# Four small inputs of a decoder layer built on chip from rows and own columns instead of being loaded

## The edit

Four inputs are no longer loaded whole. `FIRSTROWS` (two rows of 896 numbers) and `ENDROWS` (two rows of 640) are loaded instead, and a matmul with these rows spreads them over the 128 partitions.

- The distance table: one matmul of two rows forms t - position in a score bank; two operations of VectorE set the masked places and write the table to SBUF.
- The residual rows: eight matmuls of the own columns with the identity turn them into a `lin` bank, ScalarE copies it to `H`. The gain is multiplied into the own columns only after that.
- The spatial bias: one more matmul into the second half of the `sgu` bank, from one row; VectorE adds it in the same count of operations, from PSUM.
- The last norm's weights: one matmul into `heads` behind the first chunk of the down projection, and a copy by ScalarE.

```diff
@@ -57,12 +57,12 @@
-LIN = (["rs", "vals", "qu", "hid", "v", "m0", "m1", "pb", "pa", "o", "mk1", "mq", "mo"]
+LIN = (["rows", "rs", "vals", "qu", "hid", "v", "m0", "m1", "pb", "pa", "o", "mk1", "mq", "mo"]
        + [f"gu{n}" for n in range(GU)] + ["dn"])
...
          "m1", "pb", "pa", "h00", "h01", "mq", "x", "xo0", "xo1", "h10", "h11"] + [f"gu{n}" for n in range(GU)])
-SCORE = ["kc", "vc"] + [f"t{n}" for n in range(4)] + ["mem", "t4", "t5", "t6", "t7", "cmp", "rsm", "mk0", "ss0", "mv1", "xs", "ss1", "ss2"]
+SCORE = ["kc", "vc", "dist"] + [f"t{n}" for n in range(4)] + ["mem", "t4", "t5", "t6", "t7", "cmp", "rsm", "mk0", "ss0", "mv1", "xs", "ss1", "ss2"]
@@ -70,7 +70,7 @@
 _cols = [("gmem", KT), ("gq", KT), ("gf", KT), ("bm", 2 * KT), ("lng", 4), ("slope", 8), ("islope", 4),
-         ("valid", 1), ("gw", KT * 24), ("pe", 32), ("w2k", P), ("w2v", HD), ("ident", P), ("fold", P), ("tab", T),
+         ("valid", 1), ("gw", KT * 24), ("pe", 32), ("w2k", P), ("w2v", HD), ("ident", P), ("fold", P),
          ("tabc", P), ("wst", 4 * OWN), ("tri", OWN)]
...
@@ -362,6 +368,7 @@
             sp.dma_start(CST[:, 0:NCOL], cst[:, 0:NCOL]).then_inc(cst_loaded, 16)
+            sp.dma_start(FIRSTROWS[:, :], rows).then_inc(rows_loaded, 16)
             load(3)
@@ -376,14 +383,10 @@
             load(14)
-            sp.dma_start(H[:, :], xo).then_inc(h_loaded, 16)
-            sp.dma_start(BB[:, :, :], bsp.partition_broadcast(P)).then_inc(bsp_loaded, 16)
             for i in range(15, NCHUNK):
...
                 if i == C["gu"] + 16:
-                    for half in range(2):
-                        sp.dma_start(GF[half * OWN:(half + 1) * OWN, :],
-                                     gfin[half * T:(half + 1) * T].partition_broadcast(OWN)).then_inc(gf_loaded, 16)
+                    sp.dma_start(ENDROWS[:, :], end).then_inc(end_loaded, 16)
             sp.wait_ge(out1_ready, 1)
@@ -431,7 +434,7 @@
                 if n == 2:
-                    pool.wait_ge(gf_loaded, 32)
+                    pool.wait_ge(gf_ready, 1)
                     pool.wait_ge(h_added, 5)
@@ -473,6 +476,8 @@
             high(C["vals"])
+            act.wait_ge(own_turned, 1)
+            act.activation(H[:, :], lin("rows")[:, :], ACT.Copy).then_inc(h_ready, 1)
             act.wait_ge(rs_summed, 1)
@@ -615,6 +620,8 @@
                                ACT.Tanh, scale=0.5).then_inc(f_tanh, 1)
+            act.wait_ge(gf_spread, 1)
+            act.activation(GF[:, :], OB[:, :], ACT.Copy).then_inc(gf_ready, 1)
             h_square(2, 0)
@@ -653,7 +660,6 @@
             dve.wait_ge(xcsq_ready, 1)
-            dve.tensor_tensor(XC[:, :, :], XC[:, :, :], by_k(GMIX, KT, P), ALU.mult).then_inc(xc_ready, 1)
             step(dve.tensor_tensor(XCSQ[:, 0:4, :], XCSQ[:, 0:4, :], XCSQ[:, 4:8, :], ALU.add))
@@ -665,6 +671,8 @@
             ins.then_inc(rs_diag, 1)
+            dve.wait_ge(own_turned, 1)
+            dve.tensor_tensor(XC[:, :, :], XC[:, :, :], by_k(GMIX, KT, P), ALU.mult).then_inc(xc_ready, 1)
@@ -679,6 +687,9 @@
+            dve.wait_ge(dist_spread, 1)
+            step(dve.tensor_scalar(TAB[:, :], score("dist")[:, :], 0.0, MASKED, ALU.is_lt, ALU.mult))
+            dve.tensor_tensor(TAB[:, :], TAB[:, :], score("dist")[:, :], ALU.max).then_inc(dist_ready, 1)
             dve.wait_ge(gate_tanh, 1)
@@ -713,7 +724,7 @@
                     h = t % 2 * 4 + t // 2
-                    dve.tensor_tensor_reduce(PP[:, t % 3, :], score(f"t{t}")[:, :], cc("tab"), cc("slope", h, h + 1), 3e38,
+                    dve.tensor_tensor_reduce(PP[:, t % 3, :], score(f"t{t}")[:, :], TAB[:, :], cc("slope", h, h + 1), 3e38,
                                              ALU.add, ALU.min, MN[:, t:t + 1]).then_inc(p_max, 1)
@@ -765,13 +776,13 @@
                     dve.wait_ge(sgu_done, 1)
-                    dve.wait_ge(bsp_loaded, 16)
                     sz = UZ[:, :].rearrange("p (g t) -> p g t", g=4)
                     dve.wait_ge(u_ready, 1)
-                    dve.tensor_tensor(sz, turn("sgu")[:, 0:4 * OWN].rearrange("p (g t) -> p g t", g=4), by_k(cc("lng"), 4, OWN),
-                                      ALU.mult).then_inc(sgu_read, 1)
+                    step(dve.tensor_tensor(sz, turn("sgu")[:, 0:4 * OWN].rearrange("p (g t) -> p g t", g=4),
+                                           by_k(cc("lng"), 4, OWN), ALU.mult))
+                    dve.scalar_tensor_tensor(sz, turn("sgu")[:, 4 * OWN:T].rearrange("p (g t) -> p g t", g=4), float(D), sz,
+                                             ALU.mult, ALU.add).then_inc(sgu_read, 1)
                     dve.wait_ge(sgu_read, 1)
-                    step(dve.tensor_tensor(sz, sz, BB[:, :, :], ALU.add))
                     dve.scalar_tensor_tensor(OS[:, :, :].rearrange("p g t -> p (g t)"), UZ[:, :], 0.5, U[:, :], ALU.mult,
...
@@ -984,6 +994,13 @@
+            bank = new_lin("rows")
+            pe.wait_ge(xc_loaded, 16)
+            pe.wait_ge(cst_loaded, 16)
+            for k in range(KT):
+                ins = pe.matmul(bank[k // 4 * OWN:(k // 4 + 1) * OWN, k % 4 * P:(k % 4 + 1) * P], XOWN[k], IDENT, start=True,
+                                stop=True)
+            ins.then_inc(own_turned, 1)
             pe.wait_ge(xsum_ready, 2)
@@ -1055,6 +1072,9 @@
             first_layer(0, GFST)
+            bank = new_score("dist")
+            pe.wait_ge(rows_loaded, 16)
+            pe.matmul(bank[:, :], AT, FROM, start=True, stop=True).then_inc(dist_spread, 1)
             turns("qu")
@@ -1117,9 +1137,11 @@
                     for g in range(4):
-                        ins = pe.matmul(bank[:, g * OWN:(g + 1) * OWN], VZ[:, 0, g * P:(g + 1) * P],
+                        pe.matmul(bank[:, g * OWN:(g + 1) * OWN], VZ[:, 0, g * P:(g + 1) * P],
                                         cc("wst", g * OWN, (g + 1) * OWN), start=True, stop=True)
-                    ins.then_inc(sgu_done, 1)
+                    pe.wait_ge(rows_loaded, 16)
+                    pe.matmul(bank[:, 4 * OWN:T], ONES[0:1, :], ROWS[0:1, 0:4 * OWN], start=True,
+                              stop=True).then_inc(sgu_done, 1)
                 if t == 8:
@@ -1268,6 +1290,8 @@
                         turns(f"gu{GU - 1}")
+                        pe.wait_ge(end_loaded, 16)
+                        pe.matmul(OB[:, :], ENDROWS[:, 0:P], ENDROWS[:, P:P + T], start=True, stop=True).then_inc(gf_spread, 1)
                 else:
@@ -1362,6 +1386,8 @@
     p = np.arange(P)[:, None]
+    half = (p[0:2] == np.arange(P)[None] // OWN).astype(x.dtype)
+    end = np.concatenate([half, f["norm_final"].reshape(2, T)], axis=1)
     in_maps = []
@@ -1392,18 +1418,18 @@
         col("fold", p % OWN == np.arange(P)[None] % OWN)
-        dist = t - np.arange(T)[None]
-        col("tab", np.where(dist >= 0, dist, MASKED))
         i = np.arange(CB)
...
         col("tri", local[:, None] <= (own % P)[None])
+        pair = np.stack([np.r_[np.ones(P), -np.arange(T)], np.r_[t[:, 0], np.ones(T)]])
+        line = f["b_spatial"][0][:, own % P].reshape(1, -1)
+        line = np.concatenate([pair, np.concatenate([line, np.zeros_like(line)])], axis=1).astype(x.dtype)
         in_maps.append({"w0": w0, "wst": wst, "x0T": x0T, "xT": xT, "xcT": features(x[chunk]),
-                        "xo": np.ascontiguousarray(x[own].reshape(OWN, 2, T).transpose(1, 0, 2).reshape(P, T)), "memT": memT,
-                        "cst": cst, "bsp": np.ascontiguousarray(f["b_spatial"][0][:, own % P]),
-                        "gfin": np.ascontiguousarray(f["norm_final"])})
+                        "memT": memT,
+                        "cst": cst, "rows": line, "end": end})
     nc = bacc.Bacc("TRN2", target_bir_lowering=False, num_devices=1)
```

More of the change, by code:

```diff
@@ L101, with build @@
 SPLIT = [C["keys"], C["keys"] + 1, C["vals"], C["mk0"], C["mk1"], C["mv"], C["mv"] + 1]
-def build(nc, w0, wst, x0T, xT, xcT, xo, memT, cst, bsp, gfin, out):
+def build(nc, w0, wst, x0T, xT, xcT, memT, cst, rows, end, out):
     import concourse.bass as bass
@@ L159, in build @@
         XR = at("xr", o, [P, 2]); o += 8
-        BB = at("b_spatial", o, [P, 4, OWN]); o += 4 * OWN
         RS = at("rs", o, [P, T]); o += T
@@ L170, in build @@
         PCTD = at("cmp_probs_t", o, [P, PAIRS, P]); o += PAIRS * P
+        HV4 = at("hid_v4", o, [P, 2, 4, CB]); o += 8 * CB
+        FIRSTROWS = at("first_rows", o, [2, P + T + 4 * OWN])
+        AT, FROM, ROWS = FIRSTROWS[:, 0:P], FIRSTROWS[:, P:P + T], FIRSTROWS[:, P + T:P + T + 4 * OWN]
         VCMP = at("cmp_values", o, [P, P]); o += P
-        HV4 = at("hid_v4", o, [P, 2, 4, CB]); o += 8 * CB
         ON = at("o_nsa", o, [P, PAIRS, OWN]); o += PAIRS * OWN
-        OS = at("o_sgu", o, [P, 4, OWN]); o += 4 * OWN
+        OS = at("o_sgu", o, [P, 4, OWN]); o += 8 * OWN
         SG = at("gate_tanh", o, [P, 2 * KT, OWN]); o += 2 * KT * OWN
@@ L205, in build @@
         V = at("values", o, [P, TB, 2 * P]); o += TB * 2 * P
+        TAB = at("distance", o, [P, T]); o += T
```

(11 more changed lines are left out.)

## The program it belongs to

```python
def rmsnorm(x, g):
    return x * rsqrt(mean(x * x) + EPS) * g

def layer(x, mem):                                   # x: 512 x 1024, mem: 256 x 1024
    xn = rmsnorm(x, norm_mix)
    q, kvc, kvs, kvw, uv, g = split(xn @ w_in)
    # 8 heads of 64, 2 key groups; every score gets - slope[head] * (t - position), where position <= t
    o_nsa = g0 * attend(q, compress(kvc)) + g1 * attend(q, kvs) + g2 * attend(q, kvw)
    u, v = split(gelu(uv))
    s = tril(w_spatial) @ layernorm(v, ln_sgu) + b_spatial.T   # per chunk of 128 tokens, 4 groups
    o_sgu = u * s
    m0, m1 = split(sigmoid(xn @ w_merge + b_merge))
    h = x + (m0 * (o_nsa @ w_proj_a) + m1 * (o_sgu @ w_proj_b)) @ w_out
    h = h + softmax(rmsnorm(h, norm_mem_q) @ w_mq @ K_mem.T / sqrt(128)) @ V_mem @ w_mo
    gate, up = split(rmsnorm(h, norm_ffn) @ w_gate_up)         # 2 x 2816
    h = h + (silu(gate) * up) @ w_down
    return rmsnorm(h, norm_final)
```

## Baseline

| | before |
|---|---|
| device time, median of 3 (range) | 248.2 us (247.94 to 248.25) |
| the profiled execution: its own time | 246.6 us |
| its span, slowest of 8 cores (all cores) | 244.8 us (242.2 to 244.8) |
| TensorE (PE) busy, share of the span | 226.5 us, 93% |
| VectorE (DVE) busy | 77.9 us, 32% |
| ScalarE (ACT) busy | 69.3 us, 28% |
| GpSimd (POOL) busy | 11.6 us, 5% |
| moved by DMA | 76.97 MB, mean 314 GB/s |
| load of the constants (`cst`) | 848.0 KB |

### Its profile

How to read it: one execution, slowest core, us unless ns; L and a number is a source line. 1 busy time by engine, 2 the same in 40 slices (tenths; PEclk the granted TensorE clock), 3 DMA queues, 4 the chain that set the end, 5 groups by cost and what they waited for, 6 DMA issues and landing times.

```text
span 244.8 us, 3210 instructions; the slowest of 8 cores (242.2 to 244.8 us)
## 1 busy us (share of the span) xinstructions
PE 226.5 (93%) x1312; PEld 128.7 (53%) x1312; DVE 77.9 (32%) x170; ACT 69.3 (28%) x134; POOL 11.6 (5%) x25
## 2 busy tenths in 40 slices
PE   8879999999999999999799999889999999959671
PEld 8757889946533445754639777433333334313120
DVE  0365963500608767771362502020110110100002
ACT  5758201071424556551331312211011101100002
POOL 2000504000000100000000000000000000000002
PEclk9987989998898999999998989999889988897996
DMA  6999999999999999999999999999999999999931
GB/s 142 315 327 330 337 331 333 331 352 333 260 321 343 336 343 328 348 304 303 332 348 331 348 337 351 325 349 345 348 325 290 352 321 361 340 336 343 302 132 43
DMA packets 12670, 76.97 MB, mean 314 GB/s; under 512 B 1392, under 2 KB 1776, under 8 KB 4080
## 3 DMA queue, kind: packets, MB, share of 16 engines
q1 hardware_dynamic: 12512, 76.64, 94.9%
q10 hardware_dynamic: 144, 0.13, 0.2%
HBM read 76.51 MB, written 0.26 MB: 314 GB/s over the span
## 4 chain that ended last, share of the span: by engine, by line
PE 75%; DMA 16%; DVE 2%; issue 2%; SPq 1%; ACT 1%; POOL 1%; POOLq 0%; DVEq 0%; ACTq 0%
PE lin L928 35%; DMA w_raw<-wst 13%; DMA x_raw<-xT 3%; PE lin L1027 3%; PE lin L1052 3%; PE heads L1209 3%; PE score L1052 2%; PE score L1209 2%; PE turn L941 2%; PE lin L1006 2%; PE score L983 2%; PE score L1071 2%; PE turn L983 2%; PE turn L1079 2%; PE lin L1041 2%; PE heads L1090 2%
## 5 line engine op out<-in xcount | busy, mean ns | idle before, releaser
L928 PE MATMUL lin<-w_raw,h_turned 128*64 128x512 f32 (+1 forms) x224 | 48.2, 587 | 0.2 <-issue 0.2
L928 PEld LDWEIGHTS lin<-w_raw,h_turned 128*64 128x64 f32 x224 | 16.7, 147 | 26.6 <-issue 24.4
L928 PE MATMUL lin<-w_raw,hidden 128*64 128x512 f32 x80 | 21.0, 660 | 6.5 <-DMA w_raw<-wst 6.5
L928 PE MATMUL lin<-w_raw,xc 128*64 128x512 f32 x96 | 23.7, 627 | 0.0
L640 DVE TENSOR_TENSOR w_lo<-w_raw,w_hi 128x2048 fp32r<-128x2048 f32 x7 | 16.0, 2287 | 2.4 <-ACT w_hi L459 2.4
L928 PEld LDWEIGHTS lin<-w_raw,hidden 128*64 128x64 f32 x80 | 6.3, 147 | 19.8 <-issue 19.6
L877 DVE SCALAR_TENSOR_TENSOR ffn_tanh<-ffn_tanh,turn 128x256 f32<-128x256 f32 (+1 forms) x6 | 2.4, 399 | 42.1 <-ACT ffn_tanh L615 42.1
L459 ACT ACTIVATE w_hi<-w_raw 128x2048 fp32r<-128x2048 f32 x6 | 11.4, 1908 | 13.4 <-DMA w_raw<-wst 7.6
L449 ACT ACTIVATE tok<-lin,rq 128x512 f32<-128x512 f32 (+1 forms) x7 | 4.4, 627 | 35.3 <-PE lin L928 27.2
L825 DVE SCALAR_TENSOR_TENSOR h<-lin,h 128x256 f32<-128x256 f32 x6 | 2.3, 419 | 36.4 <-PE lin L1279 26.0
L578 ACT ACTIVATE h_sq<-h 128x256 f32<-128x256 f32 x6 | 2.4, 409 | 34.1 <-DVE h L825 34.1
(11 more groups left out here) (233 smaller groups left out, 376.8 us busy)
## 6 DMA issues: line engine op xcount, KB each, us to landing
w_raw<-wst SPq DMA_DIRECT2D x66, 1024.0 KB, 19.8
w_raw<-w SPq DMA_DIRECT2D x4, 256.0 KB, 6.5
x_raw<-xT SPq DMA_DIRECT2D x2, 512.0 KB, 10.5
mem_raw<-memT SPq DMA_DIRECT2D x1, 1024.0 KB, 10.2
w_raw<-wst SPq DMA_DIRECT2D x2, 512.0 KB, 30.1
cst<-cst SPq DMA_DIRECT2D x1, 848.0 KB, 17.7
x_raw<-xT SPq DMA_DIRECT2D x3, 256.0 KB, 6.3
xc<-xcT SPq DMA_DIRECT2D x1, 512.0 KB, 16.0
```

The lines of the kernel that those rows point to most:

```text
L928: ins = pe.matmul(dst[s * OWN:(s + 1) * OWN, 0:width], x, w[:, (2 * u + s) * width:(2 * u + s + 1) * width], start=first and u == 0, stop= ...
```

## Expected

The loads were taken to bound the kernel, TensorE close behind. 248.2 - 2.8 us for the bytes gave 245.4; with a little taken back for nearly spent slack, 245.7 us was forecast, between 244.6 and 247.3.

## Measured

Run time went up by 0.58%.

The changed kernel takes 249.44 us (median of 18 runs, 248.33 to 250.28) against 248.07 us before (18 runs). The ratio is 1.0058, with a 95% interval of 1.0032 to 1.0084: it is slower by about 1.4 us, where a gain of 2.5 us had been forecast.

What follows compares the result with a forecast made beforehand.

Steps and rivals of the forecast that it cites:

- That the loads bound the kernel: Between 204 and 220 us the DMA engines are always busy at 343 GB/s; TensorE, close behind, is busy 13.45 of 16.
- that the bytes are worth 2.8 us: Four pieces, 0.92 MB, leave the load stream; at 317 to 343 GB/s this saves 2.7 to 2.9 us.
- That the queue is never empty and every later chunk moves up: In the load queue, all 2.7 to 2.9 us saved lie on the path that sets the end.
- The cost on TensorE: Added matmuls: own rows 1.4 us, distance table 0.47, bias about 0.25, norm weights 0.47; 2.6 us in all.
- That TensorE's 6.4 us of idle time at the end could pay for work anywhere: TensorE's slack between 204 and 235 us covers 2.6 us of added work plus 2.8 of earlier loads, 5.4 us.
- The way to the slower side: Distance table before first scores delays scaled queries; TensorE stalls 2 to 3 us, ending about 249.2 us; slower: chance 0.06.

## Afterwards

### Why the prediction was wrong

**The main cause.** The change puts 3.7 us of matmuls on TensorE ahead of 105 us and takes 640 of the 896 KB out of the load queue ahead of 70 us. Most loads may run only 8 chunks ahead of TensorE. In the memory attention TensorE frees no slot for some 11 us, and the loads that were issued by then must last. TensorE comes there later (149.9 us instead of 144.6, mean of the cores) while fewer bytes are queued, and all loads that may be issued have landed before the next slot is free. The DMA engines then stand still: 5.5 us per core between 140 and 170 us, where the kernel before had none. That is more than the 3.2 us of DMA work that the change saves, and the last load lands 2.1 us later, not earlier.

That it takes both halves of the change is seen when they are run apart, each against the kernel before on the same chip. With the loads left out and nothing put on TensorE the time was 1.1% below the kernel before; with TensorE's work alone and the loads kept it was 0.7% above; with both, as changed, it is 0.6% above, where the two alone would give 0.4% below. Once the work was there, leaving out the bytes gained nothing that these runs can tell from noise. The gap, an estimate from these ratios, is 2.3 us; the DMA engines idled 2.2 us per core with the bytes alone gone, 0.8 with the work alone added and 5.5 with both, 2.5 more than the sum.

And the moment of the work matters: with the same four loads left out, four extra matmuls near 35 us (4.0 us) gave 249.6 us, and the same matmuls between 170 and 204 us gave 244.8 us, on one chip where the kernel before took 246.4. On the die with the higher clock that was 3.3 us of difference in the mean span, on the other 4.3.

**That the loads bound the kernel: right; that the bytes are worth 2.8 us: right in number, partly by luck.** With the loads left out and nothing put on TensorE the kernel took 244.22 us against 246.88, 2.7 us less. But its DMA engines worked 227.6 us instead of 232.1, 4.5 us less, and idled 2.2 us in the hole (profiled executions on two chips), so the 2.7 us are what two effects left that the sum did not have.

**That the queue is never empty and every later chunk moves up: wrong, and this is the step that turned the sign.** The DMA share of 0.99 to 1.00 before told that the engines were busy, not how much was still waiting behind them. The time from issue to landing tells it. For the weight chunks issued between 135 and 150 us the median was 17.0 us before and 9.3 after, and for those issued between 150 and 165 us 10.0 us before and 6.3 after. The first difference, 7.7 us on the slowest core of each, is by estimate about 5 us of TensorE's lateness and 2 us of bytes gone (640 KB at 317 to 343 GB/s). The thin place, 10.0 us between 17.0 and 15.0 us ahead of it and behind it, was to be seen in the trace of the kernel before. Once there is a hole, what lies behind it hangs on when TensorE frees the slots, and the bytes saved ahead of it no longer help. The Trainium skill, Perfetto Trace Analysis, Optimization Strategy, says that the most-contended engine can change over time with the regimes of a kernel. The trace agrees: in most stretches the DMA share is 0.99 or 1.00, but from 150 to 165 us the loads wait for TensorE, with a share of 0.03 in one 3 us window.

**The cost on TensorE: taken as 2.6 us, measured 4.9.** The price of a 512-column float32 matmul was read from the chain's piece of 7.53 us, x16, as 7.53/16 = 0.47 us. But the x16 are eight matmuls of the program: each counts as two instructions, and one takes 0.94 us. Measured were 1.79 us for the eight own-row matmuls (taken as 1.4), 1.26 to 1.28 for the table (0.47), 0.62 for the bias (0.25) and 1.24 for the last norm's weights (0.47). The 128-column price came from transposes, which count once each; the own rows are plain matmuls with the identity, x16 in the profile for eight.

**That TensorE's 6.4 us of idle time at the end could pay for work anywhere: wrong.** It pays for work behind the memory attention. With the four extra matmuls there the kernel stayed 1.6 us faster than before; with the same four near 35 us it was 3.3 us slower than before by the median, although on the die with the higher clock its mean span stayed 1.0 us below. With the right prices the account was overdrawn too, 4.9 + 2.8 = 7.7 us out of 6.4, but that alone, by estimate, still gives 248.2 - 6.4 + 4.9 = 246.7 us, a gain.

**The way to the slower side: right in its side, wrong in its reason.** It had VectorE's table hold up the scaled queries for 2 to 3 us, so that TensorE's own chain set the end at about 249.2 us. In the changed kernel TensorE waited 0.2 us for them on the slowest core and not at all on the others, and on all 8 cores the chain still ends over the last load. That 249.2 lies next to the measured 249.44 us is luck. That side was given a chance of 0.06.

**What stays open.** With TensorE's work added and the four loads put back, the kernel took 248.64 us against 246.88 although the DMA engines idled only 0.8 us per core between 140 and 170 us. Its last load lands at 235.0 us in the mean of the cores, against 234.0 in the kernel before (profiled executions on two chips); that is 1.0 of the 1.8 us, and the rest is not explained. In the profiled executions TensorE's granted clock fell from 0.933 to 0.919; over all 18 runs of the changed kernel its mean was 0.916. The matmuls and the wait are 3.9 of the 5.2 us by which TensorE is later near 145 us, and a lower clock fits the rest. Whether the change lowers the clock was not shown: with the work added and the loads kept it was 0.950 and 0.929 on the two dies, against 0.948 and 0.922 before on that chip. If it does, TensorE comes later still and the same hole grows. Where the loads are left out with nothing in their place, the residual rows hold zeros and the table, the bias and the gain constants; whether such values alone change the clock was not tested.

### What to carry to other kernels

When loads run ahead of TensorE by a fixed number of buffers, look for the stretch where the time from issue to landing is shortest. Here the queue was nearest to running dry there, and bytes removed and TensorE work added ahead of it made it run dry. Trading a load for compute should pay if the compute is put behind that stretch; that was tried with matmuls that nobody reads, not with the four inputs themselves. And before a count of a row is divided into its time, match it with the count of operations in the program.

### What was not expected of the hardware

A load of few bytes can cost more of the queue than its size tells. In the kernel before, the residual rows and the broadcast bias (256 KB in packets of 2 KB and 128 KB in packets of 1 KB) pass at about 64 to 70 us, and there the engines are fully busy at a lower rate. The last two columns are the DMA share and the GB/s:

```profile
61.00:64.00 3.00, 3.00 (x40) 2.06 (x38) 1.88 (x5) 0.66 (x2) 0.00 (x0) 0.81 1.00 314
64.00:67.00 3.00, 3.00 (x10) 1.35 (x7) 2.36 (x10) 1.84 (x6) 0.00 (x0) 0.86 1.02 222
67.00:70.00 3.00, 3.00 (x8) 1.33 (x8) 0.21 (x1) 1.94 (x3) 0.00 (x0) 1.00 0.94 251
70.00:73.00 3.00, 3.00 (x14) 0.78 (x12) 0.00 (x0) 0.00 (x0) 0.00 (x0) 0.89 1.04 369
```

At a share of 1.02 and 0.94 only 222 and 251 GB/s were moved, against 369 in the window behind. The 1 KB packets, the bias's 128 and 256 of the output at the end, took 84.6 ns each in the mean of the cores; with the bias gone, the others took 45.9. So a 1 KB packet of the broadcast took three times 84.6 less twice 45.9, about 162 ns. The residual rows' 2 KB packets took 95 ns and the 8 KB packets of the weights 388 ns, so the low rate is the bias's alone. The Trainium skill, Perfetto Trace Analysis, DMA Optimizations, says that transfers below 2 KB have a notable cost each. The trace bears that out for the broadcast, and not for the output, whose 45.9 ns for 1 KB are no more per byte than 388 ns for 8 KB: size alone does not explain the 162 ns.

A matmul of two rows was no cheaper than one of 128. The one of two rows by 512 columns (the distance table, x2) held TensorE for 1.26 to 1.28 us, while the eight with all 128 rows that follow a few us later in the same chain took 7.64/8 = 0.96 us each. That it cost more need not be due to its few rows: the clock was 0.81 around it and 0.93 over the eight, and the four extra matmuls with 128 rows, when placed singly between others, took 1.06 to 1.27 us as well.
